# Strassen-Winograd FFN: weight sums moved from GpSimd to accumulating DMAs and VectorE, with paired splits and a new product order

**Profile.** The page is one execution under the profiler, slowest core; times in us unless marked ns, Lnnn a source line. Parts: engine busy times, 40 slices in busy tenths (PEclk is TensorE's granted clock), DMA queues, the critical chain, the costliest instruction groups (busy, mean ns, idle before and its releaser), DMA issues.

```text
span 1448.3 us, 25903 instructions
## 1 busy us (share of the span) xinstructions
PE 1302.1 (90%) x10321; PEld 1234.7 (85%) x10321; DVE 1121.4 (77%) x1450; ACT 608.0 (42%) x1052; POOL 525.6 (36%) x350
## 2 busy tenths in 40 slices
PE   5888988899868999999999999997888989898877
PEld 5788988898868999999888898797788888898777
DVE  6989989899888357676766535447899989998986
ACT  5454444444544224326534613224444354444433
POOL 4565566546631000002111000103566566556530
PEclk8999999999999999999999999998999999999988
DMA  4322333243233322324055754612322423333321
GB/s 141 88 58 73 104 87 88 62 114 88 59 84 92 89 74 74 88 74 132 13 132 188 226 182 146 233 30 59 88 81 66 117 59 90 87 90 86 88 59 62
DMA packets 208185, 139.44 MB, mean 96 GB/s; under 512 B 5526, under 2 KB 196224, under 8 KB 208068
## 3 DMA queue, kind: packets, MB, share of 16 engines
q1 hardware_dynamic: 200240, 110.39, 27.3%
q0 software_dynamic: 7664, 27.27, 5.7%
q10 hardware_dynamic: 164, 0.16, 0.0%
HBM read 129.92 MB, written 7.88 MB: 95 GB/s over the span
## 4 chain that ended last, share of the span: by engine, by line
PE 42%; DVE 27%; POOL 12%; issue 11%; ACT 5%; DMA 1%; SPq 1%; another core or an unknown queue 0%; ACTq 0%; DVEq 0%; POOLq 0%
PE ps L2080 39%; DVE ring_lo L1231 10%; POOL w_sum L552 5%; DVE x L1290 3%; POOL w_sum L557 2%; POOL hf L571 2%; POOL hf L569 2%; POOL hf L568 2%; ACT ring_hi L769 2%; DVE hf L1349 2%; ACT hs_hi L808 2%; DVE hs_lo L1357 1%; DVE gt L1343 1%; DVE evac_u L1285 1%; DVE hf L1343 1%
## 5 line engine op out<-in xcount | busy, mean ns | idle before, releaser
L2080 PE MATMUL ps<-xs_hi,ring_hi 128*128 128x272 f32 x1232 | 367.7, 298 | 60.2 <-DVE ring_lo L1231 43.4
L2080 PE MATMUL ps<-xs_lo,ring_hi 128*128 128x272 f32 x1232 | 357.0, 290 | 0.0
L2080 PE MATMUL ps<-xs_hi,ring_lo 128*128 128x272 f32 x1232 | 355.1, 288 | 0.0
L1231 DVE TENSOR_TENSOR ring_lo<-raw_job,ring_hi 128x512 fp32r<-128x512 f32 (+1 forms) x204 | 297.6, 1461 | 13.1 <-ACT ring_hi L769 10.9
L2080 PEld LDWEIGHTS ps<-xs_hi,ring_hi 128*128 128x128 f32 x1232 | 232.3, 189 | 82.3 <-DVE ring_lo L1231 68.6
L769 ACT ACTIVATE ring_hi<-w_sum 128x512 fp32r<-128x512 f32 (+1 forms) x272 | 165.1, 616 | 301.3 <-POOL w_sum L557 162.5
L552 POOL TENSOR_TENSOR w_sum<-raw_job 128x1024 f32<-128x1024 f32 (+1 forms) x68 | 185.8, 2732 | 243.7 <-DVE ring_lo L1231 147.4
L1231 DVE TENSOR_TENSOR ring_lo<-w_sum,ring_hi 128x512 fp32r<-128x512 f32 (+1 forms) x272 | 212.1, 792 | 54.1 <-ACT ring_hi L769 54.0
L2080 PE MATMUL ps<-hs_hi,ring_hi 128*128 128x272 f32 x616 | 185.6, 301 | 58.9 <-DVE x L1299 31.5
L2080 PEld LDWEIGHTS ps<-xs_hi,ring_lo 128*128 128x128 f32 x1232 | 232.9, 189 | 0.0
L2080 PEld LDWEIGHTS ps<-xs_lo,ring_hi 128*128 128x128 f32 x1232 | 232.4, 189 | 0.0
(11 more groups left out here) (395 smaller groups left out, 2199.0 us busy)
## 6 DMA issues: line engine op xcount, KB each, us to landing
raw_job<-in_ffn_w_gate SPq DMA_DIRECT2D x44, 512.0 KB, 5.1
raw_job<-in_ffn_w_up SPq DMA_DIRECT2D x44, 512.0 KB, 5.2
raw_job<-in_ffn_w_down SPq DMA_DIRECT2D x32, 512.0 KB, 5.0
raw<-in_w_in SPq DMA_DIRECT2D x30, 512.0 KB, 3.8
raw_job<-in_ffn_w_down SPq DMA_DIRECT2D x16, 384.0 KB, 3.9
kv<-in_cache_mem_k POOLq DMA_DIRECT2D x6, 1024.0 KB, 6.5
kv<-in_cache_mem_v POOLq DMA_DIRECT2D x6, 1024.0 KB, 8.5
raw<-in_w_out SPq DMA_DIRECT2D x8, 512.0 KB, 3.8
```

The source lines that it names most:

```text
L1231: dve.tensor_tensor(ring_lo[i % 4][:, 0:hs], weight(J, p_), ring_hi[i % 4][:, 0:hs].bitcast(F32), ALU.subtract).then_inc(sem("prod_lo"), 1)
L2080: return pe.matmul(out, lhsT, rhs, start=start, stop=stop, skip_group_check=onto)
```

**Timings so far.**

- time, median of 3 runs: 1450.86 us (1449.77 to 1452.04)
- profiled execution: time, span: 1450.13 us, 1448.3 us
- TensorE matmul busy: 1302.1 us (90%)
- VectorE busy: 1121.4 us (77%)
- ScalarE busy: 608.0 us (42%)
- GpSimd busy: 525.6 us (36%)
- granted TensorE clock, mean: 0.973
- chain that ended last: PE 42%, DVE 27%, POOL 12%, issue 11%, ACT 5%

**Task.**

```python
def _swiglu(x, wg, wu, wd):
    return (jax.nn.silu(x @ wg) * (x @ wu)) @ wd

x = x + 0.5 * _swiglu(_rmsnorm(x, g1), ffn1_w_gate, ffn1_w_up, ffn1_w_down)
...  # mLSTM and GLA mixer, cross attention
x = x + 0.5 * _swiglu(_rmsnorm(x, g2), ffn2_w_gate, ffn2_w_up, ffn2_w_down)
```

**Change tried.**

- A job's set of loaded weights has five slots of 128x512 in place of four blocks: the half block `src[1][0:nk]` is loaded into slots 3 and 4. When both have landed, GpSimd issues two DMAs that add a second load onto them (`accum_op=ALU.add`): the other half of the same columns onto slot 4, the first half of the first columns onto slot 3. The signs of the scheme are turned so that these are plain sums.
- The other two weight sums are made by VectorE in place, in slots 0 and 1, after the slot's own block has been split.
- High and low parts are made for two operands by one instruction (groups of two products), in a ring of five.
- P1, P6, P7 and P4 of a job add up in one PSUM bank; ScalarE copies the partial sums out between them. P3 of a job runs after P1 of the next.
- The sums of hidden activations move from GpSimd to VectorE, two of them in one instruction. GpSimd has no tensor instruction left in the FFNs; it only issues DMAs.
- The hidden features are taken in chunks of 4, 4 and 3 quads in place of 3, 4 and 4.

```diff
-        ORDER = (P1, P6, P7, P5, P2, P4, P3)
-        FIRST = (P1, P2, P7, P5, P6, P4, P3)
-        BANK = {P1: 0, P2: 0, P6: 1, P5: 2, P3: 2, P7: 3, P4: 3}
-        COMBO = {P1: 2, P2: 0, P3: 1, P4: 6, P5: 3, P6: 4, P7: 5}
-        W_RAW = {P1: 0, P2: 1, P4: 3}
-        W_SUM = {P7: 0, P5: 1, P6: 2, P3: 3}
-        CHUNKS = ((0, 3), (6, 4), (14, 4))
+        ENTRY = (P1, P2, P5, P6, P7, P4, P3)
+        X_ORDER = (1, 3, 4, 6, 5, 7, 2)
+        COMBO = {P1: 0, P2: 2, P3: 1, P4: 6, P5: 3, P6: 5, P7: 4}
+        SLOT = {P1: 0, P6: 0, P3: 1, P2: 1, P4: 2, P7: 3, P5: 4}
+        CHUNKS = ((0, 4), (8, 4), (16, 3))
...
+                k = len(SEQ)
+                if J == N_JOB * n + 2:
+                    SEQ += [(J, P1)]
+                elif JOBS[J][0] == "down" and JOBS[J - 1][0] == "up":
+                    SEQ += [(J - 1, P3), (J, P1)]
+                else:
+                    SEQ += [(J, P1), (J - 1, P3)]
+                pairs += [(k,)] if J == N_JOB * n + 2 else [(k, k + 1)]
+                k = len(SEQ)
+                SEQ += [(J, P6), (J, P5), (J, P7), (J, P2), (J, P4)]
+                pairs += [(k, k + 1), (k + 2, k + 3), (k + 4,)]
+            pairs += [(len(SEQ),)]
+            SEQ += [(N_JOB * (n + 1) - 1, P3)]
+            GROUPS += pairs
...
                 if J % N_JOB >= 2:
-                    sp.wait_ge(sem("prod_lo"), 1 + max(AT[J - 2, p_] for p_ in (P1, P2, P4)))
-                    sp.wait_ge(sem("sum_made"), 3 * (J - 1))
+                    sp.wait_ge(sem("prod_lo"), max(below(J - 2, P5), below(J - 2, P7)))
                 elif n:
                     sp.wait_ge(lo_done, N_UNIT)
-                for m in range(2):
-                    if kind == "down":
-                        src = down[n][:, k0:k0 + 2 * nq, 128 * (2 * t + m):128 * (2 * t + m) + 128]
-                    else:
-                        col = 128 * (k0 + t + nq * m)
-                        src = (gate if kind == "gate" else up)[n][:, :, col:col + 128]
-                    hs = half_size(J)
-                    dst = raw_job[J % 2][:, 2 * m * hs:2 * (m + 1) * hs].rearrange("p (k c) -> p k c", c=128)
-                    sp.dma_start(dst, src).then_inc(sem(f"job_in{J % 2}"), 16)
+                for q in (3, 4):
+                    sp.dma_start(block(q), src[1][:, 0:nk, :]).then_inc(sem(f"left_in{J % 2}"), 16)
+                if J % N_JOB >= 2:
+                    sp.wait_ge(sem("prod_lo"), max(below(J - 2, P4), below(J - 2, P5)))
+                sp.dma_start(block(2), src[1][:, nk:2 * nk, :]).then_inc(sem(f"main_in{J % 2}"), 16)
+                if J % N_JOB >= 2:
+                    sp.wait_ge(sem("prod_lo"), below(J - 2, P6))
+                    sp.wait_ge(sem("slot_sums"), SUM_NO[J - 2, P3])
+                sp.dma_start(block(0), src[0][:, 0:nk, :]).then_inc(sem(f"main_in{J % 2}"), 16)
+                if J % N_JOB >= 2:
+                    sp.wait_ge(sem("prod_lo"), below(J - 2, P3))
+                sp.dma_start(block(1), src[0][:, nk:2 * nk, :]).then_inc(sem(f"job_in{J % 2}"), 16)
...
-            def sum_weights(J):
-
-                hs, W = half_size(J), w_sum[sum_set(J)]
-                before = sum_before(J)
-                r4 = raw_job[J % 2][:, 0:4 * hs].rearrange("p (h e) -> p h e", h=4)
-                pool.wait_ge(sem(f"job_in{J % 2}"), 32 * (J // 2 + 1))
-                if before >= 0 and not sum_set(J):
-                    pool.wait_ge(sem("prod_lo"), 1 + max(AT[before, P7], AT[before, P5]))
-                pool.tensor_tensor(W[:, 0:2, 0:hs], r4[:, 2:3, :].broadcast_to([128, 2, hs]), r4[:, 0::3, :],
-                                   ALU.subtract).then_inc(sem("sum_made"), 1)
-                pool.wait_ge(sem("sum_made"), 3 * J + 1)
-                if before >= 0 and not sum_set(J):
-                    pool.wait_ge(sem("prod_lo"), 1 + AT[before, P6])
-                pool.tensor_tensor(W[:, 2, 0:hs], W[:, 1, 0:hs], r4[:, 0, :], ALU.subtract)\
-                    .then_inc(sem("sum_made"), 1)
-                pool.wait_ge(sem("sum_made"), 3 * J + 2)
-                if before >= 0 and not sum_set(J):
-                    pool.wait_ge(sem("prod_lo"), 1 + AT[before, P3])
-                pool.tensor_tensor(W[:, 3, 0:hs], r4[:, 1, :], W[:, 2, 0:hs], ALU.add)\
-                    .then_inc(sem("sum_made"), 1)
-
...
+            def add_on_load(J):
+
+                kind, n, c, t = JOBS[J]
+                k0, nq = CHUNKS[c]
+                b_, nk = 5 * (J % 2), half_size(J) // 128
+                if kind == "down":
+                    cols = [down[n][:, k0:k0 + 2 * nq, 128 * (2 * t + m):128 * (2 * t + m) + 128] for m in range(2)]
+                else:
+                    cols = [(gate if kind == "gate" else up)[n][:, :, 128 * (k0 + t + nq * m):128 * (k0 + t + nq * m) + 128]
+                            for m in range(2)]
+                pool.wait_ge(sem(f"left_in{J % 2}"), 32 * (J // 2 + 1))
+                for q, src in ((4, cols[1][:, nk:2 * nk, :]), (3, cols[0][:, 0:nk, :])):
+                    pool.dma_start(slots[:, b_ + q, 0:128 * nk].rearrange("p (k c) -> p k c", c=128), src,
+                                   accum_op=ALU.add).then_inc(sem(f"sum_in{J % 2}"), 16)
+
+            for J in range(N_JOB):
+                add_on_load(J)
...
-            def prod_hi(i):
-
-                J, p_ = SEQ[i]
-                hs = half_size(J)
-                if p_ in W_RAW:
-                    act.wait_ge(sem(f"job_in{J % 2}"), 32 * (J // 2 + 1))
-                else:
-                    act.wait_ge(sem("sum_made"), 3 * J + {P7: 1, P5: 1, P6: 2, P3: 3}[p_])
-                if i == N_PROD:
-                    act.wait_ge(pe_unit, N_UNIT - 1)
-                if i == N_PROD + 2:
-                    act.wait_ge(pe_unit, N_UNIT)
-                if i >= 4:
-                    act.wait_ge(sem("prod_mm"), i - 3)
-                act.activation(ring_hi[i % 4][:, 0:hs], weight(J, p_), ACT.Copy).then_inc(sem("prod_hi"), 1)
+            def split_hi(g):
+
+                last_ = GROUPS[g][-1]
+                for k in GROUPS[g]:
+                    J, p_ = SEQ[k]
+                    if p_ in (P1, P4):
+                        act.wait_ge(sem(f"main_in{J % 2}"), 32 * (J // 2 + 1))
+                    elif p_ == P2:
+                        act.wait_ge(sem(f"job_in{J % 2}"), 16 * (J // 2 + 1))
+                    elif p_ in (P5, P7):
+                        act.wait_ge(sem(f"sum_in{J % 2}"), 32 * (J // 2 + 1))
+                    else:
+                        act.wait_ge(sem("slot_sums"), SUM_NO[J, p_])
+                if last_ % N_PROD >= 5:
+                    act.wait_ge(sem("prod_mm"), last_ - 4)
+                elif last_ >= N_PROD:
+                    act.wait_ge(pe_unit, N_UNIT - (1 if last_ - N_PROD < 2 else 0))
+                act.activation(ring_part(g, 0), sources(g), ACT.Copy).then_inc(sem("prod_hi"), 1)
...
+                if p_ in (P1, P6, P7):
                     act.wait_ge(sem("prod_mm"), k + 1)
-                    if J >= 2:
-                        act.wait_ge(sem("u_made"), J - 1)
-                    act.activation(evac_a[J % 2][:, :], ps[:, bank_of(J, P1), 0:HT], ACT.Copy)\
-                       .then_inc(sem("a_copied"), 1)
-                if p_ == P2 and kind == "gate":
+                    if J >= 2 and p_ != P7:
+                        act.wait_ge(sem("fs_read"), J - 1)
+                    if J >= 1 and p_ == P7:
+                        act.wait_ge(sem("c22_read"), J)
+                    act.activation(part_of(J, p_), ps[:, x_bank(J), 0:HT], ACT.Copy, scale=-1.0 if p_ == P7 else 1.0)\
+                       .then_inc(sem("part_made"), 1)
...
+            def split_lo(g):
+
+                dve.wait_ge(sem("prod_hi"), g + 1)
+                dve.tensor_tensor(ring_part(g, 1), sources(g), ring_part(g, 0).bitcast(F32), ALU.subtract)\
+                   .then_inc(sem("prod_lo"), 1)
+                for k in GROUPS[g]:
+                    J, p_ = SEQ[k]
+                    b_, hs = 5 * (J % 2), half_size(J)
+                    if p_ == P1:
+                        dve.wait_ge(sem("prod_lo"), g + 1)
+                        dve.wait_ge(sem(f"sum_in{J % 2}"), 32 * (J // 2 + 1))
+                        dve.tensor_tensor(slots[:, b_, 0:hs], slots[:, b_, 0:hs], slots[:, b_ + 4, 0:hs], ALU.add)\
+                           .then_inc(sem("slot_sums"), 1)
+                    if p_ == P2:
+                        dve.wait_ge(sem("prod_lo"), g + 1)
+                        dve.wait_ge(sem("slot_sums"), SUM_NO[J, P6])
+                        dve.tensor_tensor(slots[:, b_ + 1, 0:hs], slots[:, b_ + 1, 0:hs], slots[:, b_, 0:hs], ALU.add)\
+                           .then_inc(sem("slot_sums"), 1)
...
+            def h_sums(J):
+
+                Q = quad_of(J)
+                dve.wait_ge(sem("h_made"), 4 * Q + 1)
+                dve.tensor_tensor(hf8[:, 4:6, :], hf8[:, 1:3, :],
```

(250 more changed lines are left out.)

281 lines of the change are left out of this document (96 added, 185 removed).

**After the run.** The edit saved 7.0% of the run time.

The kernel after takes 1347.26 us (median of 4 runs, 1344.57 to 1352.96) against 1450.32 us: a ratio of 0.9297 with a 95% interval of 0.926 to 0.9333, 103 us less. The profiled execution has a span of 1342.8 us and a mean granted clock of 0.971 (0.973 before), so the clock has no part in the difference.

What follows compares the result with a forecast made beforehand. TensorE, fed late by VectorE in both FFN stages, was taken as the bound; about 70 us of a possible 117 us would come off 1450.32 us, giving 1380 us, range 1335 to 1490.

Steps and rivals of the forecast that it cites:

- That TensorE waits for VectorE, and what can be had: Both FFN stages: VectorE feeds TensorE late; 21 ns over each of 5,544 matmuls, about 117 us to be had, no more.
- The ceiling: FFN stages: at most about 117 us to gain, from 130 ns a matmul in a full stretch against 151 usual.
- That 70 us of it would be gained: FFN stages: about 70 of the 117 us gained, since split, product and evacuation still wait for each other in order.
- VectorE's sum: VectorE in the FFNs: low parts 218 us less, block sums 87 and hidden sums 33 us added, net about 98 us less.
- low parts: VectorE's low-part subtractions: 297.6 + 212.1 us fall to about 291 us, in pairs of blocks at 1224 ns.
- block sums: Added to VectorE: 136 block sums at some 0.64 us, 87 us.
- hidden sums: Added to VectorE: hidden sums of 22 quads at some 1.5 us, 33 us.
- The price in DMA: FFN jobs: accumulated blocks at one to three times plain price, 7 to 11 us DMA against 10.9 us of matmuls; just fits.
- the way to the other side: Accumulated packet costs four times a plain one: 13.2 us DMA per job, kernel ends at about 1485 us; slower 0.26.

**Why the prediction was right.**

**The main cause.** The kernel got faster because GpSimd no longer runs tensor instructions during the FFN stages. While it ran them, VectorE's instructions with both operands in SBUF were held up, VectorE fed TensorE late, and TensorE sat idle. Two runs show it from both sides: the kernel before with nothing changed but GpSimd's sums cut to 8 columns took 1316.65 us against 1450.72, and the kernel after with 416 us of GpSimd adds that nothing waits for took 1479.22 us against 1347.26. The second shows that the hold-up alone can cost this much (with at most about 39 of the 132 us for a lower clock, an estimate). How the 134 us of the first divide between the hold-up and the place of GpSimd's sums between a load and its split was not separated. The hold-up can be seen in the timeline of the kernel before (start us, us, engine, instruction):

```profile
208.17 3.15 POOL L552 TENSOR_TENSOR w_sum<-raw_job 128x1024 f32<-128x1024 f32 x1
208.99 0.42 DVE L1314 TENSOR_TENSOR gt<-gt,ps 128x272 f32<-128x272 f32 x1
209.34 2.53 DVE L1231 TENSOR_TENSOR ring_lo<-raw_job,ring_hi 128x512 fp32r<-128x512 f32 x1
211.40 1.61 POOL L557 TENSOR_TENSOR w_sum<-w_sum,raw_job 128x512 f32<-128x512 f32 x1
...
211.92 0.39 PE L2080 MATMUL ps<-xs_hi,ring_hi 128*128 128x272 f32 x1 [0.61 <-DVE ring_lo L1231]
```

VectorE's subtraction, which takes 0.68 us in the kernel after with all weight sums on VectorE, begins beside GpSimd's sum and ends at 211.87, 0.55 us after that sum ended at 211.32, as if it had done most of its work when that sum was done. TensorE's next matmul waited for just this subtraction. The instruction ahead of it, with one operand in PSUM, kept its 0.42 us. The Trainium skill, page "SBUF — State Buffer", section "SBUF: two separate sides", calls the port pair that VectorE and GpSimd share an exclusive lock, which a VectorE instruction with two SBUF inputs needs against a GpSimd instruction that reads SBUF. The trace agrees: 2.53 us beside GpSimd, 0.68 us without its tensor work, and no loss for the one that reads PSUM.

**That TensorE waits for VectorE, and what can be had.** Right in kind, too small in size. The ceiling was put at 117 us, from 130 ns a matmul in the fullest stretch seen before, where TensorE was busy for 56.95 of 60 us. Without gaps it is 125.5 ns (478 in 60 us), so 5,544 x (150.8 - 125.5) = 140 us, an estimate, since 150.8 ns is one stretch's. That no more than 117 us could be had is refuted by the 134 us that the cut of GpSimd's time gave.

**That 70 us of it would be gained.** This is the term that was mis-sized: the time fell by 103 us. I held back part of the ceiling for engines that still wait for each other in order. In the steady part they hardly do: VectorE needs 48 of 60 us and TensorE is busy for 59.80 to 60. The cut of GpSimd's time alone gave 134 us, close to the whole 140 us.

**VectorE's sum.** The terms stated came out: low parts 288.4 us (291 forecast), block sums 46.0 + 45.8 = 91.8 us (87), hidden sums 15.9 + 19.5 = 35.4 us (33). For the low parts that is luck in part: all were counted as pairs of full blocks at 1224 ns, but 72 of the 274 instructions are single, which costs more, and 34 are of shorter blocks, which costs less. Left out were the partial sums that ScalarE now copies from PSUM and other instructions that had been held up (the low parts of the hidden activations fell from 61.7 to 50.5 us): VectorE lost 176 us in all, not 98.

**The price in DMA, and the way to the other side.** An accumulated packet was given one to three times the price of a plain one and came out at 64.5 against 30.1 ns, 2.1 times. So a job of 84 matmuls needs 4.8 + 4.1 = 8.9 us of DMA against 84 x 125.5 ns = 10.5 us of TensorE, and the engines are busy for about 80% of the stage. At four times, a job would have needed 12.5 us and not have fitted; how far it can go was not tried. The Trainium skill, page "Collectives: The Full Stack", section "The bandwidth ceiling: the fold count and why AG ≠ RS ≠ AR", says of ReduceScatter that the add in its DMAs needs two source reads, and that this halves its rate against AllGather. The 2.1 times measured here, for another kind of transfer, is close to that; no run here shows whether it has the same reason.

**What the DMAs themselves are worth.** With the two sums of the DMAs made by VectorE the kernel took 1372.70 us, by GpSimd 1373.20: the DMAs give 25 us. On VectorE they raise its busy time from 945.4 to 1029.9 us; on GpSimd the hold-up returns (1431 ns for a subtraction of a pair in place of 1224). With all four weight sums on GpSimd it took 1401.08, which is still 50 us below the kernel before; order, sums in PSUM, pairs (some 7 us, at the edge of the noise, from a run without them) and the hidden sums on VectorE share that, and only the pairs were separated.

**Where the rest of the ceiling went.** The kernel after is 28 us longer (profiled spans of 1342.8 and 1314.5 us) than the one before with GpSimd's time cut, and all of it lies in the two FFNs. By the tiles' view, the first matmul of the layer between them starts at 414.0 us against 398.2, and from the last one of that layer to the end it is 407.7 against 395.0 us. The waits of TensorE in the entry to the first FFN (20 to 75 us) of the kernel after:

```profile
PE ps L2117 <- ACT sig L765: 6.6, 1, 6.6
PE ps L2117 <- issue: 4.1, 2, 3.5
PE ps L2117 <- DVE ring_w L1274: 2.6, 1, 2.6
```

In the kernel with the cut the first of these is 2.0 us. In the first entry VectorE waits until 26.4 us for accumulated blocks before it makes the first inputs: a block is loaded, waited for, and loaded onto again, some 3.4 + 5.6 us from issue to landing by the medians, 7.3 + 7.0 us on the chain of this entry. The granted clock is lower there too: 0.71, 0.91 and 0.91 in the 20 us stretches from 20 to 80 us, against 0.78, 1.00 and 1.00 with the cut. That the chain of loads costs the whole 28 us is argued, not shown.

**What to carry to other kernels.**

Look at the mean duration of a VectorE instruction against its shortest, by operands: if those with two SBUF operands are stretched (1498 ns against 682 for 128x512) and those that read PSUM are not, GpSimd's work is being paid on VectorE's time. Moving it away can be worth much even where GpSimd has no place in the chain: adds that nothing waits for had 0% of it and cost 132 us. Spare DMA capacity can do sums, at about twice the price of a plain load in DMA time and one more landing in latency; check that a job's packets fit into a job's TensorE time. Take the ceiling of a gain from a stretch in which the engine has no gap at all.

**What the runs showed of the hardware that was not expected.**

- Work on GpSimd that nothing waits for cost 132 us of 1347 (416 us of adds, 240 of them): nearly a third of its length, a lower clock included (at most about 39 us, an estimate). VectorE's instructions that read PSUM kept their time beside it.
- An accumulating DMA onto SBUF cost 64.5 ns per 512-byte packet (an estimate, and on another queue) against 30.1 for a plain load, and beside DMA engines that were busy for 80% of the stage VectorE's subtraction kept its 1.22 us and TensorE its 125.5 ns.
